# Attention weights scaled by ScalarE, output products regrouped over the heads of a tile, and forget gates in two passes, in a retention and forgetting-attention step

## The chip, the cores and the metric

The kernel runs on one core of a Trainium2 chip. The metric is the device time of one execution in microseconds (us); several executions of a kernel are compared by their median. TensorE (PE in the profile; its weight loads are PEld), VectorE (DVE), ScalarE (ACT), GpSimd (POOL) and SyncE (SP) each work through their own list of instructions in order and meet only through semaphores.

## What is computed

Two layers run over 1024 prompt tokens and 8 sample streams of 16 tokens (together 9 tiles of 128 tokens). Layer 0 is a retention layer. From its output come shared keys, values and one forget gate per head; layer 1 is attention over these keys with a decay F[t]-F[s], where F is the running sum of the logarithm of the gates. The two parts that matter here:

```python
k, v, f = jnp.split(h @ kv_w, [KV_W, 2 * KV_W], axis=-1)      # f: 8 columns
logf = jax.nn.log_sigmoid((f + kv_fb).astype(F32))
...
s = jnp.einsum('bqkgd,bskd->bkgqs', q, k) * (FOX_DH ** -0.5)
s = s + fq_ - fk[:, :, :, None, :]
s = jnp.where(kpos[None, :] <= qpos[:, None], s, -jnp.inf)
p = jax.nn.softmax(s, axis=-1)
o = jnp.einsum('bkgqs,bskd->bqkgd', p, v)
...
o = o.reshape(b, L, FOX_W) * jax.nn.silu(g)
return x + gate[:, None, :] * (o @ w_out)
```

## The kernel before

Every large matrix product is made in three passes: each float32 operand is split into a high part (a cast by ScalarE) and a low part (a subtraction by VectorE), and TensorE adds high by high, high by low and low by high in PSUM.

**Forget gates.** In the stage `trunk`, `forget` (line 1239) multiplies the 8 gate columns with 1152 tokens, in 3 groups of 384 tokens by 8 depth tiles. Each depth tile takes three passes, 72 matmuls of 128x384 in all. The stationary operand is a window of 128 columns of `wf_parts` (the high columns, then the low columns, with zeros around them), set so that the 8 results of group n land in the rows 32n to 32n+7. VectorE's `forget_rows` (L1643) then adds the bias, `forget_size` and `forget_gates` and two ScalarE functions make log f.

**The tail.** The function `tail` is layer 1's attention with its output projection. It runs over 9 steps: s = 0 is the tile of samples, s = 1 to 8 are the prompt tiles, and tile s attends to s blocks of 128 keys. Each step has 8 heads i = 0 to 7; a unit u = 8s + i is one head of one tile. One unit passes through all engines, two units ahead in its first half:

- TensorE makes the scores of unit u+2 (L2040) while it is at unit u.
- VectorE's `softmax(u+2)` adds the decays and finds the largest score (L2265, L2272, L2275); ScalarE's `exp(u+2)` (L2174) takes the exponential and its sum.
- VectorE's `over_sum(u+1)` (L2280) takes the reciprocal of the sum, and POOL's `normalise(u+1)` (L2222) multiplies the weights by it, in place.
- TensorE's `turn_weights(u)` (L2053) waits for that (`p_normed`) and transposes the blocks of weights, four to a PSUM bank. ScalarE casts a bank to `pT_hi` (L2190), VectorE subtracts to `pT_lo` (L2289).
- At every odd head, `values_of_pair` (L2080) multiplies values with the weights of two heads, once `pT_lo` is there; VectorE's `output_of_pair` (L2302) takes the result with its gate.

Between these lies work that prepares the next tile and finishes the last one. `extras` names what is transposed beside the weights: at heads 2 and 6 two halves of the next queries, at head 4 the next keys (`turn`, L2008; then `move` on ScalarE, L2138 and L2143, and `lower` on VectorE, L2320). These transposes and those of the weights share two PSUM banks in a fixed ring: the n-th transposed group waits until the group n-2 has been read by its last reader, which is `pT_lo` for weights and `lower` for queries and keys.

The output projection of tile s-1 is 16 products (`end`, L2089, three matmuls of 128x512 each: column halves c = 0 and 1, 8 heads each) that TensorE makes inside tile s. `COUNT` says how many at each head: 0, 2, 2, 2, 2, 2, 3, 3. They stand behind the extra transposes and ahead of `values_of_pair`. Their operands are the split outputs `oT_hi` (`high`, L2168) and `oT_lo` (`low_part`, L2343), made at the heads 0 and 1 of tile s. VectorE's `end_out_of` (L2354) takes each finished column half out of PSUM, at head 5 and at head 0 of the next tile, and POOL's `residual` (L2229) adds it to the input and stores it.

Of the kernel before, what the change touches and what calls it, by code (L numbers as in the profile page):

```python
# [29 lines left out]
P = 128  # L30
# [702 lines left out]
def trunk(pr, room, x_rows, weights, after):  # L733
# [15 lines left out]
    with ExitStack() as ctx:  # L749
# [51 lines left out]
        wf_parts = sb("wf_parts", [P, 2 * BR + 2 * KT * FH + P - FH], F32R)  # L801
# [318 lines left out]
        def _(pe):  # L1120
# [118 lines left out]
            def forget():  # L1239
                pe.wait_ge(wf_split, 2)  # L1240
                pe.wait_ge(scaled, T)
                pe.wait_ge(*kept[T - 1])
                for n in range(3):
                    for k in range(KT):
                        for m, (a, b) in enumerate(((0, hT_hi), (KT, hT_hi), (0, hT_lo))):
                            w0 = 2 * BR + (a + k) * FH - n * BR
                            ins = pe.matmul(ps_t[:, n // 2, n % 2, 0:NB3], wf_parts[:, w0:w0 + P], b[:, k, n * NB3:(n + 1) * NB3], start=k + m == 0, stop=k == KT - 1 and m == 2)
                ins.then_inc(f_done, 1)

            def logf_products():  # L1250

                pe.wait_ge(decay_in, 16 * 6)
                pe.wait_ge(ones_set, 2)
                pe.wait_ge(f_own, 3)
# [84 lines left out]
        def _(act):  # L1339
# [46 lines left out]
            for n in range(M0, N):  # L1386
# [38 lines left out]
                if m0 == 5 * T + 1:  # L1425
                    act.wait_ge(f_own, 6)
                    act.activation(f_abs[:, :], f_abs[:, :], ACT.Exp, scale=-1.0).then_inc(f_exp, 1)
                    act.wait_ge(f_exp, 1)
                    act.activation(f_abs[:, :], f_abs[:, :], ACT.Ln, bias=1.0).then_inc(f_exp, 1)
                if j == NG + 2 and t == 0:  # L1430
                    act.wait_ge(wf_clear, 1)
                    act.wait_ge(wf_in, 64)
                    act.copy(wf_parts[:, 2 * BR:2 * BR + KT * FH], wf[:, :]).then_inc(wf_split, 1)
# [105 lines left out]
        def _(dve):  # L1539
# [98 lines left out]
            def forget_rows():  # L1638

                dve.wait_ge(f_done, 1)  # L1640
                for b in range(3):
                    rows_of = slice(b * BR, b * BR + FH)
                    dve.tensor_scalar(f_sb[rows_of, :], ps_t[rows_of, b // 2, b % 2, 0:NB3], f_bias[rows_of, 0:1], None, ALU.add).then_inc(f_own, 1)  # L1643

            def forget_size():

                dve.wait_ge(f_own, 3)
                dve.tensor_scalar(f_abs[:, :], f_sb[:, :], -1.0, None, ALU.mult).then_inc(f_own, 1)
                dve.wait_ge(f_own, 4)
                dve.tensor_tensor(f_abs[:, :], f_abs[:, :], f_sb[:, :], ALU.max).then_inc(f_own, 1)  # L1650
                dve.wait_ge(f_own, 5)
                dve.tensor_scalar(f_sb[:, :], f_sb[:, :], 0.0, None, ALU.min).then_inc(f_own, 1)

            def forget_gates():

                dve.wait_ge(f_own, 6)
# [26 lines left out]
            for n in range(M0, N):  # L1683
# [76 lines left out]
                if j == NG + 2 and t == 0:  # L1760
                    dve.wait_ge(wf_split, 1)
                    dve.tensor_tensor(wf_parts[:, 2 * BR + KT * FH:2 * BR + 2 * KT * FH], wf[:, :], wf_parts[:, 2 * BR:2 * BR + KT * FH].bitcast(F32), ALU.subtract).then_inc(wf_split, 1)
# [3 lines left out]
def tail(pr, room):  # L1766
# [9 lines left out]
    COUNT = [0, 2, 2, 2, 2, 2, 3, 3]  # L1776
# [17 lines left out]

    ring = [("q", 0, 0), ("q", 0, 1), ("k", 0, 0), ("c", 0, 0), ("c", 1, 0), ("c", 2, 0)]
# [5 lines left out]
    for u in range(UNITS):  # L1801
        moves += [key for key in extras(u // FH, u % FH) if key[0] != "o"]
        if u // FH and u % FH < 2:
            moves.append(("h", u // FH, u % FH))
        if u % FH == 5 and u // FH + 1 < STEPS:
            moves.append(("v", u // FH + 1, 0))
    moves += [("h", STEPS, 0), ("h", STEPS, 1)]
# [3 lines left out]
    with ExitStack() as ctx:  # L1811
# [168 lines left out]
        def _(pe):  # L1980
# [118 lines left out]
            for u in range(UNITS):  # L2099
                s, i = divmod(u, FH)  # L2100
                turn_weights(u)
                if u + 2 < UNITS:
                    scores(u + 2)
                for key in extras(s, i):
# [3 lines left out]
                else:  # L2108
                    n0 = sum(COUNT[:i])
                    for c, h in ITEMS[n0:n0 + COUNT[i]]:  # L2110
                        if h == 0 and 2 * (s - 1) + c:
                            pe.wait_ge(end_out, 2 * (s - 1) + c)
                        end(s - 1, c, h, END)
                    if i % 2:
                        values_of_pair(u)
# [10 lines left out]
        def _(act):  # L2126
# [64 lines left out]

            for key in ring[0:5]:
# [20 lines left out]
            for x in range(2):  # L2213
                high(STEPS, x)

        @block.gpsimd
        def _(pool):
            def normalise(u):

                w = s_sb[:, u % 2, 0:blocks[u] * P]  # L2220
                pool.wait_ge(rec, u + 1)
                pool.tensor_scalar(w, w, mx[:, u % 3, 2:3], None, ALU.mult).then_inc(p_normed, 1)  # L2222

# [9 lines left out]
            for u in range(FH, UNITS):  # L2233
                s, i = divmod(u, FH)
                normalise(u)
                if s >= 2 and i == 2:
                    residual(s - 2, 1)
                if i == 7:
                    residual(s - 1, 0)
            residual(STEPS - 2, 1)  # L2240

        @block.vector
        def _(dve):
# [116 lines left out]
            for u in range(UNITS):  # L2360
                s, i = divmod(u, FH)
                if s and i == 5:
                    end_out_of(s - 1, 0, END)
                if s >= 2 and i == 0:
                    end_out_of(s - 2, 1, END)
# [6 lines left out]
                if s and i < 2:  # L2372
                    low_part(s, i)
                if u + 1 == UNITS:
                    end_out_of(STEPS - 2, 1, END)
                    low_part(STEPS, 0)
# [104 lines left out]
```

## Time and profile before

| | before |
|---|---|
| median of 3 runs | 1731.58 us (1730.63 to 1734.28) |
| the profiled execution, its time | 1734.45 us |
| its span, first to last instruction | 1732.6 us |
| busy PE / DVE / ACT / POOL | 1667.3 / 818.2 / 566.5 / 492.2 us |

The profile is of one execution. Matmuls are pipelined and the ends of their bars are modelled, so that a busy share near 100% does not mean that no time is lost: the starts of neighbouring matmuls show how fast they follow each other. Where an engine sat idle, the row says for how long and what ended the wait.

### The profile page before, as it was taken

The page shows a single profiled execution, that of the slowest core. Times are in us where ns is not written, and L with a number is a line of the kernel's source. Part 1 is how long each engine was busy: PE and PEld are TensorE (multiplying, and loading weights), DVE is VectorE, ACT ScalarE, POOL GpSimd, SP SyncE. Part 2 cuts the span into 40 slices and gives each one's busy share as a digit, 9 for nine tenths or more (in the row PEclk, how much of TensorE's full clock was granted, in tenths as well). Part 3 has the DMA queues.
Part 4 walks back from the last instruction along what each step waited for, and adds up shares of the span by engine and source line. Part 5 has one row for each costly group of instructions (what it writes and reads, how often), then busy time and mean ns, then how long its engine had stood idle before and what let it go on. Part 6 is the DMA issues. An engine that isn't in the chain of part 4 may idle for free.

```text
span 1732.6 us, 22111 instructions
## 1 busy us (share of the span) xinstructions
PE 1667.3 (96%) x8401; PEld 1330.4 (77%) x8401; DVE 818.2 (47%) x1657; ACT 566.5 (33%) x934; POOL 492.2 (28%) x565
## 2 busy tenths in 40 slices
PE   3999999999999999999999999999999998999998
PEld 2899997777876766667668888888788886787887
DVE  4664442212244454545543333665554015777774
ACT  4221121111133435444430223523322116444442
POOL 2111111211123434333322223414210001555553
PEclk9999999999999999999999999999999999999999
DMA  9545545563556767667663312231323725555441
GB/s 299 186 147 180 172 149 200 174 219 128 168 166 205 239 186 229 191 219 241 202 229 122 110 39 89 98 98 57 105 82 103 202 98 158 187 155 174 153 140 63
DMA packets 145338, 275.40 MB, mean 159 GB/s; under 512 B 18099, under 2 KB 64335, under 8 KB 145234
## 3 DMA queue, kind: packets, MB, share of 16 engines
q1 hardware_dynamic: 112450, 181.92, 33.3%
q0 software_dynamic: 32784, 92.08, 15.7%
q8 instruction: 67, 1.10, 0.3%
q14 instruction: 37, 0.30, 0.1%
HBM read 193.51 MB, written 80.43 MB: 158 GB/s over the span
## 4 chain that ended last, share of the span: by engine, by line
PE 79%; DVE 7%; ACT 3%; issue 3%; POOL 2%; DMA 2%; SPq 0%; DVEq 0%; POOLq 0%; ACTq 0%
PE trunk_ps L1133 28%; PE in_ps_o L537 12%; PE in_ps_o L533 11%; PE trunk_ps L1128 5%; PE tail_ps L2089 5%; PE trunk_ps L1176 3%; PE trunk_ps L1160 3%; PE tail_ps L2080 2%; PE tail_ps L2040 2%; DVE room L1573 1%; PE in_ps_o L558 1%; PE trunk_ps L1171 1%; PE tail_ps L2053 1%; POOL room L1443 1%; PE trunk_ps L1236 1%
## 5 line engine op out<-in xcount | busy, mean ns | idle before, releaser
L1133 PE MATMUL trunk_ps<-w_hi,hT_hi 128*128 128x512 f32 x880 | 361.2, 410 | 0.6 <-DVE w_lo L210 0.6
L1133 PE MATMUL trunk_ps<-w_hi,hT_lo 128*128 128x512 f32 x880 | 349.4, 397 | 0.0
L1133 PE MATMUL trunk_ps<-w_lo,hT_hi 128*128 128x512 f32 x880 | 347.5, 395 | 0.0
L1133 PEld LDWEIGHTS trunk_ps<-w_hi,hT_hi 128*128 128x128 f32 x880 | 165.6, 188 | 55.0 <-issue 17.5
L1133 PEld LDWEIGHTS trunk_ps<-w_lo,hT_hi 128*128 128x128 f32 x880 | 165.8, 188 | 42.8 <-issue 5.0
L1133 PEld LDWEIGHTS trunk_ps<-w_hi,hT_lo 128*128 128x128 f32 x880 | 165.6, 188 | 39.9
L210 DVE TENSOR_TENSOR w_lo<-w_raw,w_hi 128x1024 fp32r<-128x1024 f32 x76 | 96.5, 1271 | 116.5 <-ACT w_hi L198 111.2
L2222 POOL TENSOR_SCALAR tail_s_sb<-tail_s_sb,tail_mx 128x128 f32<-128x128 f32 (+7 forms) x64 | 110.3, 1724 | 138.9 <-DVE tail_mx L2280 138.9
L533 PE MATMUL in_ps_o<-hT_hi,w_hi 128*128 128x384 f32 x384 | 130.7, 340 | 0.4 <-DVE hT_lo L664 0.4
L533 PE MATMUL in_ps_o<-hT_hi,w_lo 128*128 128x384 f32 x384 | 129.2, 336 | 0.0
L533 PE MATMUL in_ps_o<-hT_lo,w_hi 128*128 128x384 f32 x384 | 129.2, 336 | 0.0
L537 PE MATMUL in_ps_o<-w_hi,hT_hi 128*128 128x512 f32 x288 | 114.4, 397 | 0.0
L537 PE MATMUL in_ps_o<-w_hi,hT_lo 128*128 128x512 f32 x288 | 114.3, 397 | 0.0
L537 PE MATMUL in_ps_o<-w_lo,hT_hi 128*128 128x512 f32 x288 | 113.3, 393 | 0.0
L1491 POOL TENSOR_TENSOR room<-room 128x512 f32<-128x512 f32 x36 | 46.0, 1276 | 223.8 <-ACT room L1383 223.8
L717 DVE TENSOR_TENSOR room<-in_ps_o,room 128x512 fp32r<-128x512 f32 x36 | 24.9, 691 | 159.1 <-ACT room L491 159.1
L1503 POOL TENSOR_TENSOR room<-room 128x512 f32<-128x512 f32 x36 | 51.5, 1431 | 135.9 <-DVE room L1697 135.9
L198 ACT CAST w_hi<-w_raw 128x1024 fp32r<-128x1024 f32 x80 | 83.4, 1043 | 9.6 <-DMA w_raw<-in_a_w_in 9.6
L2174 ACT ACTIVATE tail_s_sb<-tail_s_sb,tail_mx 128x256 f32<-128x256 f32 (+7 forms) x72 | 53.8, 747 | 96.0 <-DVE tail_mx L2275 91.3
L1581 DVE BATCH_NORM_STATS2 trunk_st<-trunk_ps 128x6 f32<-128x512 f32 x36 | 25.1, 698 | 120.2 <-PE trunk_ps L1176 108.7
L422 POOL DMA_DIRECT2D scratch_qkT<-room x48 | 26.0, 542 | 189.7 <-DVE room L708 160.0
L533 PEld LDWEIGHTS in_ps_o<-hT_hi,w_hi 128*128 128x128 f32 x384 | 72.2, 188 | 10.0 <-issue 7.3
(272 smaller groups left out, 3237.6 us busy)
## 6 DMA issues: line engine op xcount, KB each, us to landing
w_raw<-in_a_w_in SPq DMA_DIRECT2D x96, 256.0 KB, 3.6
room<-in_state_ret SPq DMA_DIRECT2D x64, 256.0 KB, 4.2
out_state_sample<-room POOLq DMA_DIRECT2D x64, 256.0 KB, 6.8
room<-in_b_ada_w SPq DMA_DIRECT2D x24, 512.0 KB, 6.8
scratch_qkT<-room POOLq DMA_DIRECT2D x48, 192.0 KB, 2.2
scratch_v_hi<-room POOLq DMA_DIRECT2D x36, 256.0 KB, 2.6
scratch_v_lo<-room POOLq DMA_DIRECT2D x36, 256.0 KB, 3.1
scratch_o<-room POOLq DMA_DIRECT2D x36, 256.0 KB, 3.2
```

The costliest lines, as they stand in the source:

```text
L198: act.copy(pr.w_hi[:, slot, sub * KS:(sub + 1) * KS, :], pr.raw[:, sub % 2]).then_inc(pr.hi_done, 1)
L210: dve.tensor_tensor(pr.w_lo[:, slot, sub * KS:(sub + 1) * KS, :], pr.raw[:, sub % 2], pr.w_hi[:, slot, sub * KS:(sub + 1) * KS, :].bitcast ...
L533: ins = pe.matmul(ps_o[:, bank(c, t), 0:NB3], w[:, s, k, w0:w0 + P], h[:, k, n * NB3:(n + 1) * NB3], start=k + m == 0, stop=k == KT - 1 an ...
L537: ins = pe.matmul(ps_o[:, bank(c, t), :], h[:, k, t * P:(t + 1) * P], w[:, s, k, :], start=k + m == 0, stop=k == KT - 1 and m == 2)
L1128: ins = pe.matmul(ps[:, bank, :], w[:, (C0 + j) % 2, k, f * P:(f + 1) * P], h[:, k, tok], start=k + m == 0, stop=k == KT - 1 and m == 2)
L1133: ins = pe.matmul(ps[:, bank, :], h[:, k, t * P:(t + 1) * P], w[:, (C0 + j) % 2, k, :], start=k + m == 0, stop=k == KT - 1 and m == 2)
L1160: ins = pe.matmul(ps[:, PS_U + a, :], k[:, a * P:(a + 1) * P], v[:, n % 2], start=m == 0, stop=m == 2)
L1176: ins = pe.matmul(ps[:, PS_O, :], q[:, a, :], state[:, a, :], start=False, stop=a == 1)
L1503: pool.tensor_tensor(x1[:, t, cols_], x1[:, t, cols_], tmp[:, :], ALU.add).then_inc(added, 1)
L2089: ins = pe.matmul(ps[:, bank, :], a, w[:, c, h, :], start=h + m == 0, stop=h == FH - 1 and m == 2)
L2174: act.activation(w, w, ACT.Exp, bias=mx[:, u % 3, 0:1], scale=-1.0, accum_out=mx[:, u % 3, 1:2]).then_inc(p_done, 1)
L2222: pool.tensor_scalar(w, w, mx[:, u % 3, 2:3], None, ALU.mult).then_inc(p_normed, 1)
```

## The change

Three things are changed.

1. `normalise` leaves POOL for ScalarE: an activation (Copy) with the reciprocal as its scale, right behind the casts of unit u. POOL keeps only the residual adds and their stores.
2. On TensorE the products `end` move ahead of the extra transposes of the same head, and `COUNT` is two lists: 0, 2, 3, 3, 3, 2, 3, 0 in tile 1, and 3, 2, 2, 1, 3, 2, 3, 0 from tile 2 on. For that the first half of the split outputs is made at head 7 of its own tile and the second half at head 0 of the next (`halves`), and `end_out_of` moves to the heads 4 and 7.
3. `wf_parts` holds the high and low columns of four depth tiles interleaved so that the low columns stand 32 columns behind the high ones: one pass over `hT_hi` and one over `hT_lo` make the products with both. The results of the low columns land 32 rows further down, and VectorE adds them in three more instructions.

```diff
@@ forget
-                        for m, (a, b) in enumerate(((0, hT_hi), (KT, hT_hi), (0, hT_lo))):
-                            w0 = 2 * BR + (a + k) * FH - n * BR
+                        for m, b in enumerate((hT_hi, hT_lo)):
+                            w0 = 2 * BR + k // 4 * 2 * BR + k % 4 * FH - n * BR
@@ forget_rows
+                dve.wait_ge(f_own, 3)
+                for b in range(3):
+                    rows_of = slice(b * BR, b * BR + FH)
+                    low_of = slice((b + 1) * BR, (b + 1) * BR + FH)
+                    dve.tensor_tensor(f_sb[rows_of, :], f_sb[rows_of, :], ps_t[low_of, b // 2, b % 2, 0:NB3], ALU.add).then_inc(f_own, 1)
@@ tail
-    COUNT = [0, 2, 2, 2, 2, 2, 3, 3]
+    COUNT = [[0, 2, 3, 3, 3, 2, 3, 0], [3, 2, 2, 1, 3, 2, 3, 0]]
+    def halves(s, i):
+        if s == 1 and i < 2 or s >= 2 and i == 0:
+            yield "h", s, i if s == 1 else 1
+        if s and i == 7:
+            yield "h", s + 1, 0
@@ tensor
                 if u + 2 < UNITS:
                     scores(u + 2)
+                if s:
+                    count = COUNT[min(s, 2) - 1]
+                    n0 = sum(count[:i])
+                    for c, h in ITEMS[n0:n0 + count[i]]:
+                        if h == 0 and 2 * (s - 1) + c:
+                            pe.wait_ge(end_out, 2 * (s - 1) + c)
+                        end(s - 1, c, h, END)
                 for key in extras(s, i):
                     turn(key)
                 if s == 0:
                     values_of_samples(u)
-                else:
...
-                        end(s - 1, c, h, END)
-                    if i % 2:
-                        values_of_pair(u)
+                elif i % 2:
+                    values_of_pair(u)
@@ scalar
+            def normalise(u):
+                w = s_sb[:, u % 2, 0:blocks[u] * P]
+                act.wait_ge(rec, u + 1)
+                act.activation(w, w, ACT.Copy, scale=mx[:, u % 3, 2:3]).then_inc(p_normed, 1)
...
                 weights_out(u)
+                if FH <= u + 1 < UNITS:
+                    normalise(u + 1)
                 for key in extras(s, i):
-                    if key[0] == "o":
-                        high(s, i)
-                    else:
+                    if key[0] != "o":
                         move(key)
-                if s >= 2 and i < 2:
-                    high(s, i)
+                for _, e, x in halves(s, i):
+                    high(e, x)
                 if i == 5 and s + 1 < STEPS:
                     move_values(s + 1)
                 if u + 2 < UNITS:
                     exp(u + 2)
@@ gpsimd
-            for u in range(FH, UNITS):
-                s, i = divmod(u, FH)
-                normalise(u)
-                if s >= 2 and i == 2:
-                    residual(s - 2, 1)
-                if i == 7:
-                    residual(s - 1, 0)
-            residual(STEPS - 2, 1)
+            for e in range(STEPS - 1):
+                for c in range(2):
+                    residual(e, c)
@@ vector
-                if s and i == 5:
+                if s and i == 4:
                     end_out_of(s - 1, 0, END)
-                if s >= 2 and i == 0:
-                    end_out_of(s - 2, 1, END)
+                if s and i == 7:
+                    end_out_of(s - 1, 1, END)
                 if u + 1 < UNITS:
                     over_sum(u + 1)
                 if s:
                     weights_low(u)
                 if u + 2 < UNITS:
                     softmax(u + 2)
-                if s and i < 2:
-                    low_part(s, i)
...
+                for _, e, x in halves(s, i):
+                    low_part(e, x)
```

## Rows read from the trace of the kernel before

**Rows 1.** The page, busy time of TensorE, share of the span, instructions.

```profile
PE 1667.3 (96%) x8401; PEld 1330.4 (77%) x8401; DVE 818.2 (47%) x1657; ACT 566.5 (33%) x934; POOL 492.2 (28%) x565
```

**Rows 2.** Who waited for whom, 1430 to 1733: total us, times, longest.

```profile
PEld tail_ps L2053 <- POOL tail_s_sb L2222: 18.2, 16, 2.3
...
PE tail_ps L2053 <- POOL tail_s_sb L2222: 13.3, 10, 1.9
...
PEld tail_ps L2008 <- DVE tail_pT_lo L2289: 2.7, 8, 0.5
```

**Rows 3.** Timeline of PE at head 1: start, us, instruction, idle before.

```profile
1481.90 0.44 PE L2053 MATMUL tail_ps<-ident,tail_s_sb 128*128 128x128 f32 x2 [1.63 <-POOL tail_s_sb L2222]
...
1677.70 0.39 PE L2040 MATMUL tail_ps<-tail_kT_hi,tail_qT_lo 128*128 128x512 f32 x1
...
1679.94 1.09 PE L2053 MATMUL tail_ps<-ident,tail_s_sb 128*128 128x128 f32 x8 [1.85 <-POOL tail_s_sb L2222]
```

**Rows 4.** Timelines of DVE and POOL ahead of the last of these.

```profile
1676.79 0.15 DVE L2280 RECIPROCAL tail_mx<-tail_mx 128x1 f32<-128x1 f32 x1
...
1677.04 2.84 POOL L2222 TENSOR_SCALAR tail_s_sb<-tail_s_sb,tail_mx 128x1024 f32<-128x1024 f32 x1 [3.75 <-DVE tail_mx L2280]
```

**Rows 5.** POOL by line and form, 1457 to 1718: busy us, mean ns.

```profile
L2222 POOL TENSOR_SCALAR tail_s_sb<-tail_s_sb,tail_mx 128x1024 f32<-128x1024 f32 x8 | 22.8, 2846 | 15.7 <-DVE tail_mx L2280 15.7
```

**Rows 6.** Line 1365, ScalarE Copy with a scale: ns min/median/max.

```profile
L1365 ACT ACTIVATE room<-room,trunk_stat x9: 1150/1152/1157, 1061.0 to 1114.3; 128x1024 f32<-128x1024 f32 x9
```

**Rows 7.** Timelines of PE, ACT and DVE, tile 7, heads 4 to 5.

```profile
1656.02 0.66 PE L2008 MATMUL tail_ps<-ident,room 128*128 128x128 f32 x4
1656.43 0.48 PE L2089 MATMUL tail_ps<-w_hi,tail_oT_hi 128*128 128x512 f32 x1
...
1656.71 0.59 ACT L2143 CAST tail_kT_hi<-tail_ps 128x512 fp32r<-128x512 f32 x1 [1.09 <-PE tail_ps L2008]
...
1657.91 0.60 PE L2053 MATMUL tail_ps<-ident,tail_s_sb 128*128 128x128 f32 x4
...
1657.92 0.69 DVE L2320 TENSOR_TENSOR last_keys<-tail_ps,tail_kT_hi 128x512 fp32r<-128x512 f32 x1
...
1658.66 0.55 PE L2053 MATMUL tail_ps<-ident,tail_s_sb 128*128 128x128 f32 x3 [0.15 <-DVE last_keys L2320]
```

**Rows 8.** ACT by line and form, 1430 to 1733: busy us, mean ns.

```profile
L2174 ACT ACTIVATE tail_s_sb<-tail_s_sb,tail_mx 128x512 f32<-128x512 f32 x8 | 5.8, 724 | 12.6 <-DVE tail_mx L2275 12.6
...
L2190 ACT CAST tail_pT_hi<-tail_ps 128x384 fp32r<-128x384 f32 x16 | 7.6, 476 | 1.3 <-PE tail_ps L2053 1.2
```

**Rows 9.** DVE by line and form, 1457 to 1718: busy us, mean ns.

```profile
L2354 DVE TENSOR_TENSOR room<-tail_ps,room 128x512 f32<-128x512 f32 x16 | 10.9, 682 | 0.8 <-PE tail_ps L2089 0.6
...
L2289 DVE TENSOR_TENSOR tail_pT_lo<-tail_ps,tail_pT_hi 128x384 fp32r<-128x384 f32 x16 | 8.8, 548 | 1.1 <-ACT tail_pT_hi L2190 0.9
```

**Rows 10.** Timeline of PE, tile 3, head 6: turned weights, scores, then queries.

```profile
1521.38 0.49 PE L2053 MATMUL tail_ps<-ident,tail_s_sb 128*128 128x128 f32 x3
...
1522.40 0.60 PE L2008 MATMUL tail_ps<-ident,room 128*128 128x128 f32 x4
```

**Rows 11.** Timelines of PE and DVE at the last head of all.

```profile
1711.07 1.09 PE L2053 MATMUL tail_ps<-ident,tail_s_sb 128*128 128x128 f32 x8 [0.55 <-POOL tail_s_sb L2222]
...
1712.39 1.29 DVE L2289 TENSOR_TENSOR tail_pT_lo<-tail_ps,tail_pT_hi 128x512 fp32r<-128x512 f32 x2 [2.46 <-ACT tail_pT_hi L2190]
```

**Rows 12.** Timeline of PE: first of 72 forget matmuls, first matmul behind them.

```profile
1160.33 0.52 PE L1247 MATMUL trunk_ps<-hT_hi,trunk_wf_parts 128*128 128x384 f32 x2
...
1172.94 0.40 PE L1133 MATMUL trunk_ps<-w_hi,hT_hi 128*128 128x512 f32 x1
```

**Rows 13.** Timeline of DVE behind the forget matmuls, 1158 to 1183.

```profile
1173.14 1.89 DVE L1643 TENSOR_SCALAR room<-trunk_ps,trunk_f_bias 8x384 f32<-8x384 f32 x3 [9.19 <-PE trunk_ps L1247]
1178.75 1.23 DVE L1632 TENSOR_TENSOR room<-room,mod_a 128x1024 f32<-128x1024 f32 x1 [3.71 <-PE trunk_ps L1133]
```

**Rows 14.** Busy time by stretch: us, PE, PEld, DVE, ACT, POOL, clock, DMA.

```profile
1477.50:1717.00 239.50, 224.78 (x1378) 193.95 (x1378) 173.53 (x503) 110.37 (x240) 133.75 (x86) 1.00 0.47 152
```

More of the change, by code:

```diff
@@ L800, in trunk @@
         wf = at(14848, KT * FH)
-        wf_parts = sb("wf_parts", [P, 2 * BR + 2 * KT * FH + P - FH], F32R)
+        wf_parts = sb("wf_parts", [P, 2 * BR + 2 * KT * FH + P], F32R)
+        wf_high, wf_low = (wf_parts[:, 2 * BR:2 * BR + 2 * KT * FH].rearrange("p (a e c) -> p a e c", a=2, e=2)[:, :, e] for e in range(2))
+        wf_pair = wf[:, :].rearrange("p (a c) -> p a c", a=2)
         f_bias = sb("f_bias", [FR, 1])
@@ L1244, in forget @@
                     for k in range(KT):
-                        for m, (a, b) in enumerate(((0, hT_hi), (KT, hT_hi), (0, hT_lo))):
-                            w0 = 2 * BR + (a + k) * FH - n * BR
-                            ins = pe.matmul(ps_t[:, n // 2, n % 2, 0:NB3], wf_parts[:, w0:w0 + P], b[:, k, n * NB3:(n + 1) * NB3], start=k + m == 0, stop=k == KT - 1 and m == 2)
+                        for m, b in enumerate((hT_hi, hT_lo)):
+                            w0 = 2 * BR + k // 4 * 2 * BR + k % 4 * FH - n * BR
+                            ins = pe.matmul(ps_t[:, n // 2, n % 2, 0:NB3], wf_parts[:, w0:w0 + P], b[:, k, n * NB3:(n + 1) * NB3], start=k + m == 0, stop=k == KT - 1 and m == 1)
                 ins.then_inc(f_done, 1)
@@ L1253, in logf_products @@
                 pe.wait_ge(ones_set, 2)
-                pe.wait_ge(f_own, 3)
+                pe.wait_ge(f_own, 6)
                 for t in range(T):
@@ L1425, in _ @@
                 if m0 == 5 * T + 1:
-                    act.wait_ge(f_own, 6)
+                    act.wait_ge(f_own, 9)
                     act.activation(f_abs[:, :], f_abs[:, :], ACT.Exp, scale=-1.0).then_inc(f_exp, 1)
@@ L1432, in _ @@
                     act.wait_ge(wf_in, 64)
-                    act.copy(wf_parts[:, 2 * BR:2 * BR + KT * FH], wf[:, :]).then_inc(wf_split, 1)
+                    act.copy(wf_high, wf_pair).then_inc(wf_split, 1)
         @block.gpsimd
@@ L1761, in _ @@
                     dve.wait_ge(wf_split, 1)
[L1762 removed]
+                    dve.tensor_tensor(wf_low, wf_pair, wf_high.bitcast(F32), ALU.subtract).then_inc(wf_split, 1)
 def tail(pr, room):
@@ L1802, in tail @@
         moves += [key for key in extras(u // FH, u % FH) if key[0] != "o"]
-        if u // FH and u % FH < 2:
-            moves.append(("h", u // FH, u % FH))
+        moves += halves(u // FH, u % FH)
         if u % FH == 5 and u // FH + 1 < STEPS:
             moves.append(("v", u // FH + 1, 0))
-    moves += [("h", STEPS, 0), ("h", STEPS, 1)]
+    moves.append(("h", STEPS, 1))
     moved = {key: n for n, key in enumerate(moves)}
@@ L2107, in _ @@
                     values_of_samples(u)
-                else:
[L2109 to L2112, printed above, removed]
-                        end(s - 1, c, h, END)
-                    if i % 2:
-                        values_of_pair(u)
+                elif i % 2:
+                    values_of_pair(u)
             pe.wait_ge(s_read, UNITS - 1)
@@ L2212, in _ @@
                     split_hi(pr, act, C0 + 1, 1, i // 2)
-            for x in range(2):
-                high(STEPS, x)
+            high(STEPS, 1)
         @block.gpsimd
         def _(pool):
[L2218 to L2222, printed above, removed]
             def residual(e, c):
@@ L2371, in _ @@
                     softmax(u + 2)
-                if s and i < 2:
-                    low_part(s, i)
-                if u + 1 == UNITS:
-                    end_out_of(STEPS - 2, 1, END)
-                    low_part(STEPS, 0)
+                for _, e, x in halves(s, i):
+                    low_part(e, x)
                 if s == 0:
```

8 lines of the change are left out of this document (4 added, 4 removed).

## The prediction

> **What bounds the kernel now.** I read the page first: TensorE is busy for 96% of the span [rows 1], so time can only be won by taking work from TensorE, or by filling moments in which it waits. The forget gates are a case of the first, the tail of the second. I read next, for the tail, who waited for whom: TensorE's transposes of weights waited for POOL's `normalise`, and a smaller time went to extra transposes that waited for a PSUM bank that VectorE had still to read [rows 2]. The timeline places the first kind: once in each of the tiles 2 to 8, at head 1, seven times, with 1.63 us idle in the first and 1.85 us in the last. The ends of matmuls are modelled, so I measure from start to start: the last score product starts at 1677.70, one product of this size takes about 0.25 us (six of them lie between 1656.43 and 1657.91), and the next transpose starts at 1679.94: 1.99 us are lost [rows 3, 7]. The idle column is short by 0.15 us, so the seven lie between 1.75 and 2.0 us and make about 13.1 us.
>
> The cause is in the order of the lists. At head 0 TensorE has no output product. VectorE, behind the last values of the old tile, first empties an output bank and takes the reciprocal at 1676.79, and POOL starts at 1677.04 and needs 2.84 us [rows 4]. The stretch of the tiles 2 to 8 shows the rest: of 239.5 us ScalarE is busy 110 us, POOL 134 us, VectorE 174 us, at a granted clock of 1.00, so no other engine is full [rows 14]. What counts is therefore latency: who stands behind whom.
>
> **The change part by part.** The sum is made against the profiled execution, whose own time is 1734.45 us (span 1732.6); the median of the runs lies 2.87 us lower.
>
> *Forget gates.* 72 matmuls take 1172.94 - 1160.33 = 12.61 us, 0.175 each [rows 12]. One of three passes goes, 24 matmuls: -4.2 us, and the next product follows without a wait. VectorE adds three instructions of 8x384; their nearest row is the three additions of the bias, 1.89 us together, behind 9.19 us of idle time and ahead of 3.71 us more [rows 13], so they are hidden. Without that cover they would cost 1.9 us.
>
> *Scaling on ScalarE.* POOL takes 2.85 us for 1024 columns [rows 5]; a ScalarE Copy of the same shape with its scale in a column takes 1.15 us [rows 6]. The eight shapes add some 50 us of work to ScalarE, by its exponentials of the same shapes; with 110 us of 239.5 it stays below 70%. I take the scaling itself as covered by TensorE's products from then on.
>
> *Three products at head 0.* A product is three matmuls, 0.74 us [rows 7]. Three are 2.2 us of work that TensorE has anyway, put where it lost 2.0 us. With a scaling that is 1.7 us shorter too, the seven waits should go: -13.1 us. At the very last head the wait for POOL, 0.55 us idle or 0.7 from start to start [rows 11], goes as well.
>
> *Extra transposes behind the products.* Rows 7 give the chain of such a transpose. It starts at 1656.02; ScalarE's cast starts 0.69 later and takes 0.59; VectorE's subtraction follows after 0.04 and takes 0.69; TensorE may go on 0.05 behind its end: 2.06 us in all. In tiles 5 to 7, whose weights fill two banks, the second bank of the next head's weights is the one that this transpose has to leave. In the kernel before two products (1.48 us) lie between, and TensorE still waits 0.15 us for `lower` [rows 7]. In the changed kernel nothing lies between but the transpose itself (0.41) and four blocks of weights (0.41): it waits 2.06 - 0.82 = 1.2 us. Three tiles with three extra transposes each: +10.8 us. The bounds are 0.9 (ScalarE starts 0.3 sooner) and 1.5 us each. In return the old waits of the extra transposes for their own bank (2.7 us by the idle time of weight loads [rows 2]) and the three small waits for `lower` (about 0.3 each from start to start) go; since idle time of a weight load lies partly under the matmul before, I count 3.0 for both.
>
> *No products at head 7, one at head 3.* Behind the extra transpose ScalarE's list has the cast of that transpose, then the exponential of unit u+2, then the casts of head 7's weights; VectorE's has `lower`, the emptied output bank, the reciprocal, then `pT_lo`. In tile 3, from the start of the transpose: 0.69 + 0.59 + 0.04, then on VectorE 0.69 + 0.68 + 0.15 + 0.55, less 0.08 overlap at each of three joints, and 0.05: 3.2 us until the values may start [rows 4, 7, 9]. TensorE comes there after 0.41 for the transpose and 1.02 for weights and scores [rows 10]: 1.43. It waits 1.75 us, at a place where three products stood before. For tiles 1, 2 and 4, whose casts and products both change with the width, I take the same: +7.0 us. In tiles 5 to 7 TensorE has already waited for `lower`; VectorE is done about 4.0 us behind the transpose (two subtractions take 1.29 [rows 11]), TensorE comes after 3.4 to 3.8: 0.4 each, +1.2 us.
>
> The same at head 3 of tiles 2 to 4, without the emptied bank: 0.69 + 0.59, exponential 0.72 and its sum 0.09, cast 0.48, subtraction 0.55, gaps 0.08 make 3.2 us [rows 7 to 9]; TensorE needs 1.43 and one product, 0.74: a wait of 1.0, +3.1 us. At head 5 two products leave 0.3: four tiles, +1.2 us. At head 0 of tiles 2 and 3 the products wait for `low_part`, which now stands behind a softmax that is late itself: I estimate +1.2 in all, between 0 and 2.4. At the last head no product covers the way to `pT_lo`: it ends at 1713.68, TensorE is free at about 1711.92 [rows 11]: +1.8 us. The emptied banks keep their waits, at head 4 in place of head 5; I count them equal.
>
> *Sum.* Gains: 13.1 + 0.7 + 3.0 + 4.2 = 21.0. Losses: 10.8 + 7.0 + 1.2 + 3.1 + 1.2 + 1.2 + 1.8 = 26.3. Net +5.3: 1739.8 us against 1734.45, which is 1736.9 us at the median of the runs.
>
> *The clock.* The granted clock stays 1.00 through waits of 2.0 us [rows 14], and no wait of the changed kernel is forecast longer, so nothing is added. The Trainium skill speaks against the change here: by "TensorE: Matmul & The Clock Gate", Part 1, a TensorE that has been idle gets only half of its pulses until it has worked again. No wait in these rows shows that.
>
> **The rivals.**
>
> *Faster: the way to `pT_lo` is covered.* The place is heads 3, 5 and 7. If the late casts don't stand behind the exponential (because ScalarE reaches the extra transpose sooner than the 0.69 us of rows 7) or the steps overlap more than by 0.08, the waits at the values (7.0 + 1.2 + 3.1 + 1.2) and at `low_part` (1.2) don't appear. Then 21.0 are won and 10.8 + 1.8 lost: -8.4, 1723.2 us. It decides if TensorE comes to the values of head 7 later than VectorE finishes, that is if the chain of 3.2 us is in truth below 1.4. Against it: each member has its row.
>
> *The same: gains and losses cancel.* With the waits for `lower` and at head 7 as worked out and those at heads 3 and 5 and at `low_part` covered, the net is -0.2: 1731.4 us.
>
> *ScalarE becomes the bound.* If the scaling delays the casts of weights at every even head, each of 32 pairs loses some tenths of a us. At the widest tile two casts (about 1.1 us) and the scaling (1.15) end 2.9 us behind the start of the transposes, while TensorE has transposes, scores and two products for about 3.7 us. I see no wait; 32 times 0.3 us on top of the forecast would give 1746.5 us.
>
> *The clock falls.* If TensorE ran at its lower level (1.2 GHz) for as long behind each of the new waits as the wait lasts, the new waits, 26 us, would cost half as much again: about 1750 us.
>
> **How the numbers follow.** This kernel's runs differ by about 0.2%, 3.5 us, so smaller changes can't be told from none. I give the forecast (net between 2 and 9 us, its own range 1733.5 to 1741) 0.58, the cancelling case 0.24, the faster case 0.12, ScalarE 0.04 and the clock 0.02. The forecast's lower end and the cancelling case share the 0.2% band. Slower by over 0.2%: 0.58; within 0.2%: 0.28; faster: 0.14. The range for 8 in 10 runs from 1726 (half of the faster case) to 1743 us (the upper bound of 1.5 us for each of nine waits and 2.4 us at `low_part`).
>
> **What would show it.** Right: the seven waits at head 1 are gone from the timeline; TensorE waits for VectorE's `lower` (line of L2320) nine times for 1.0 to 1.4 us in tiles 5 to 7; the first value product of head 7 in tiles 1 to 4 waits for `pT_lo` for 1.5 to 2 us, that of head 3 for about 1 us; ScalarE's scaling lasts 0.4 to 1.15 us; the forget matmuls end 8.4 us after they begin. Wrong: if TensorE waits for ScalarE's scaling, ScalarE is the bound; if the waits at the values are missing, the kernel is faster than I say; if `lower` is waited for at fewer than nine places, the largest loss was put too high.

## The result, and the profile of the changed kernel

| | before | changed |
|---|---|---|
| time, median of 12 runs of each, us | 1732.07 (1728.40 to 1734.72) | 1736.49 (1734.24 to 1742.79) |
| profiled execution: own time / span, us | 1734.45 / 1732.6 | 1742.79 / 1741.0 |
| mean granted clock in it | 0.997 | 0.996 |

The ratio is 1.0027, with a 95% interval from 1.0015 to 1.0039: 4.4 us slower, against a forecast of 1736.9 us. The profiled execution of the changed kernel is the slowest of its twelve. Its busy times, from the page:

```profile
PE 1665.9 (96%) x8377; PEld 1328.9 (76%) x8377; DVE 810.3 (47%) x1660; ACT 608.8 (35%) x998; POOL 381.1 (22%) x501
```

The work moved as the diff says: 24 matmuls fewer, 64 instructions more on ScalarE and fewer on POOL [rows 1]. That the time is longer with less work on TensorE must show in its waits. The view of who waited for whom, 1430 to 1741 (total us, times, longest):

```profile
PE tail_ps L2093 <- DVE tail_pT_lo L2297: 12.2, 13, 1.9
...
PE tail_ps L2066 <- DVE tail_qT_lo L2328: 6.9, 7, 1.2
...
PE tail_ps L2066 <- DVE last_keys L2328: 2.9, 3, 1.0
```

No wait for the scaling is among the large ones any more [rows 2]; three waits for VectorE stand in its place. Of the ten in the last two rows, one lies ahead of tile 1 and stood in the kernel before too. TensorE's timeline shows four places: head 7 of tile 3, an extra transpose of tile 7 with the weights behind it, head 1 of tile 8 (the last product of head 0, then the weights), and the last head.

```profile
1530.62 0.60 PE L2021 MATMUL tail_ps<-ident,room 128*128 128x128 f32 x4
...
1531.85 0.40 PE L2053 MATMUL tail_ps<-tail_kT_hi,tail_qT_lo 128*128 128x512 f32 x1
1533.83 0.35 PE L2093 MATMUL tail_ps<-tail_pT_hi,v_hi 128*128 128x256 f32 x1 [1.59 <-DVE tail_pT_lo L2297]
...
1678.05 0.60 PE L2021 MATMUL tail_ps<-ident,room 128*128 128x128 f32 x4
1678.49 0.60 PE L2066 MATMUL tail_ps<-ident,tail_s_sb 128*128 128x128 f32 x4
1680.05 0.55 PE L2066 MATMUL tail_ps<-ident,tail_s_sb 128*128 128x128 f32 x3 [0.96 <-DVE tail_qT_lo L2328]
...
1688.95 0.39 PE L2102 MATMUL tail_ps<-w_hi,oT_lo 128*128 128x512 f32 x1
1689.19 0.93 PE L2066 MATMUL tail_ps<-ident,tail_s_sb 128*128 128x128 f32 x7
...
1720.03 1.03 PE L2066 MATMUL tail_ps<-ident,tail_s_sb 128*128 128x128 f32 x8
1722.72 0.36 PE L2093 MATMUL tail_ps<-tail_pT_hi,v_hi 128*128 128x256 f32 x1 [1.65 <-DVE tail_pT_lo L2297]
```

At head 1 the weights follow the products without a gap, 0.24 us from start to start, where rows 3 have 1.85 us idle. Behind the extra transpose the second bank of weights waits 0.96 us; from start to start (1680.05 - 1678.49, less 0.44 for four transposes) 1.12 are lost. Nine of these stand in tiles 5 to 7, of 1.12 or 1.13 each. At head 7 of tile 3 the values wait; a score product takes 0.23, so 1.75 are lost. What ScalarE and VectorE did in that time:

```profile
1531.25 0.59 ACT L2152 CAST tail_qT_hi<-tail_ps 128x512 fp32r<-128x512 f32 x1 [1.81 <-PE tail_ps L2021]
1531.73 0.72 ACT L2188 ACTIVATE tail_s_sb<-tail_s_sb,tail_mx 128x512 f32<-128x512 f32 x1
...
1532.45 0.47 ACT L2204 CAST tail_pT_hi<-tail_ps 128x384 fp32r<-128x384 f32 x1
```

```profile
1531.87 0.69 DVE L2328 TENSOR_TENSOR tail_qT_lo<-tail_ps,tail_qT_hi 128x512 fp32r<-128x512 f32 x1 [1.46 <-ACT tail_qT_hi L2152]
1532.48 0.68 DVE L2362 TENSOR_TENSOR room<-tail_ps,room 128x512 f32<-128x512 f32 x1
1533.08 0.15 DVE L2288 RECIPROCAL tail_mx<-tail_mx 128x1 f32<-128x1 f32 x1
1533.14 0.54 DVE L2297 TENSOR_TENSOR tail_pT_lo<-tail_ps,tail_pT_hi 128x384 fp32r<-128x384 f32 x1
```

Read the two lists together: ScalarE idles 1.81 us for the extra transpose, and then both lists run without a pause until `pT_lo`. The transpose starts at 1530.62, the values at 1533.83: 3.21 us, against the 3.2 of the forecast's chain.

The forget gates, on TensorE and on VectorE:

```profile
1160.68 0.34 PE L1249 MATMUL trunk_ps<-hT_hi,trunk_wf_parts 128*128 128x384 f32 x1
...
1169.10 0.39 PE L1135 MATMUL trunk_ps<-w_hi,hT_hi 128*128 128x512 f32 x1
...
1169.30 1.89 DVE L1645 TENSOR_SCALAR room<-trunk_ps,trunk_f_bias 8x384 f32<-8x384 f32 x3 [5.00 <-PE trunk_ps L1249]
1171.23 1.72 DVE L1650 TENSOR_TENSOR room<-room,trunk_ps 8x384 f32<-8x384 f32 x3
```

They take 8.42 us in place of 12.61 [rows 12], and the next product follows at once.

The forecast said that the granted clock stays at 1.00 in the tail. In this execution it doesn't. Two stretches (us, PE, PEld, DVE, ACT, POOL, clock, DMA):

```profile
1458.70:1461.60 2.90, 2.90 (x11) 2.25 (x10) 0.30 (x2) 0.00 (x0) 0.00 (x0) 0.54 0.05 18
1482.20:1485.30 3.10, 3.10 (x9) 2.38 (x9) 1.76 (x8) 1.54 (x4) 0.00 (x0) 0.51 0.72 224
```

Both lie right behind waits. The first stands behind the wait of 1.89 us for the first product of tile 1, which the kernel before reached in two shorter waits (first row the changed kernel, then the kernel before):

```profile
1458.17 0.79 PE L2102 MATMUL tail_ps<-w_hi,tail_oT_hi 128*128 128x512 f32 x1 [1.89 <-DVE oT_lo L2351]
...
1460.77 0.66 PE L2008 MATMUL tail_ps<-ident,tail_o 128*128 128x128 f32 x4 [0.29 <-DVE room L2332]
...
1462.14 0.50 PE L2089 MATMUL tail_ps<-w_hi,tail_oT_hi 128*128 128x512 f32 x1 [0.72 <-DVE oT_lo L2343]
```

The second fall stands at head 0 of tile 2, after 1.89 and 0.72 us idle within 2 us. In both TensorE is busy throughout at its lower level (1.2 GHz), and loses 2.90 x 0.46 + 3.10 x 0.49 = 2.9 us. Two more falls, near 497 and 893 us, stand in both profiles alike (0.66 over 5 us at each), which is why the table has a mean below 1.00 for the kernel before too; they drop out of the difference.

### The profile page after: what moved, and what is told of

The parts are those of the page before. It is cut to its first block, busy times and chain, and to the rows that moved or that the text cites. A ratio compares the mean times of both kernels' runs of the same rounds, so it can differ in the third digit from the quotient of the medians.

```text
span 1741.0 us, 22064 instructions
## 1 busy us (share of the span) xinstructions
PE 1665.9 (96%) x8377; PEld 1328.9 (76%) x8377; DVE 810.3 (47%) x1660; ACT 608.8 (35%) x998; POOL 381.1 (22%) x501
## 4 chain that ended last, share of the span: by engine, by line
PE 81%; DVE 6%; ACT 3%; issue 3%; DMA 2%; POOL 1%; SPq 0%; DVEq 0%; POOLq 0%
PE trunk_ps L1135 28%; PE in_ps_o L537 12%; PE in_ps_o L533 11%; PE tail_ps L2102 6%; PE trunk_ps L1130 5%; PE tail_ps L2093 3%; PE trunk_ps L1178 3%; PE trunk_ps L1162 3%; PE tail_ps L2053 2%; PE tail_ps L2066 1%; DVE room L1575 1%; PE in_ps_o L558 1%; PE trunk_ps L1173 1%; POOL room L1445 1%; PE trunk_ps L1238 1%
## 5 line engine op out<-in xcount | busy, mean ns | idle before, releaser
L1493 POOL TENSOR_TENSOR room<-room 128x512 f32<-128x512 f32 x36 | 46.0, 1277 | 223.6 <-ACT room L1385 223.6
L1505 POOL TENSOR_TENSOR room<-room 128x512 f32<-128x512 f32 x36 | 51.6, 1433 | 135.9 <-DVE room L1704 135.9
L2242 POOL TENSOR_TENSOR room<-room 128x512 f32<-128x512 f32 x16 | 20.6, 1287 | 261.4 <-DVE room L2362 261.4
L484 ACT COPY room<-in_ps_o 128x384 f32<-128x384 f32 x48 | 22.8, 480 | 153.1 <-PE in_ps_o L533 146.5
L491 ACT CAST room<-in_ps_o 128x512 fp32r<-128x512 f32 x32 | 18.8, 587 | 160.6 <-PE in_ps_o L537 160.6
```

The costliest lines, as they stand in the source:

```text
L1493: pool.tensor_tensor(o_t, o_t, g_t[:, :], ALU.mult).then_inc(gated, 1)
L1505: pool.tensor_tensor(x1[:, t, cols_], x1[:, t, cols_], tmp[:, :], ALU.add).then_inc(added, 1)
```

## The experiments

The theory (A): the parts gain what was forecast (the forget gates, the waits at head 1), and TensorE's new order loses more, because an extra transpose behind the products starts ScalarE's and VectorE's lists late. Rivals: the scaling on ScalarE itself costs (B); the products' distribution over the heads costs, not the order within a head (C); the clock costs (G). The letters D, E and F are rivals of single runs and are explained in what was expected of them.

**Each part alone.** `forget_only` is the kernel before with the new forget gates; `act_only` the kernel before with this edit; `forget_act` both.

```diff
+                act.wait_ge(rec, u + 1)
+                act.activation(w, w, ACT.Copy, scale=mx[:, u % 3, 2:3]).then_inc(p_normed, 1)
...
                 weights_out(u)
+                if FH <= u + 1 < UNITS:
+                    normalise(u + 1)
...
-                pool.wait_ge(rec, u + 1)
-                pool.tensor_scalar(w, w, mx[:, u % 3, 2:3], None, ALU.mult).then_inc(p_normed, 1)
```

> The kernel before with the forget gates in two passes and nothing else changed. Theory (24 matmuls of 0.175 us leave TensorE, VectorE's three further additions are hidden): 1732.07 - 4.2 = 1727.9 us. Rival (the saving is taken back in the trunk, by a wait of TensorE behind the forget matmuls or by VectorE's longer list): 1732 us.

> The kernel before with the scaling of the weights on ScalarE and nothing else changed. Theory A (the loss of the changed kernel comes from the new order of TensorE's list, and the scaling alone is a gain): the seven waits at head 1 shrink by 0.6 to 1.7 us each, as ScalarE's copy is that much shorter than POOL's, in all some 9 us less: 1723 us. Rival B (the scaling on ScalarE is itself what costs, because the casts of weights stand behind it): 1732 us or more, up to 1742.

> The kernel before with the scaling on ScalarE and the forget gates in two passes, the output products and extra transposes in their old places. Theory A: the sum of the two parts alone, 1732.07 - 4.2 - 9 = 1719 us, which is faster than both kernels. Rival B (the scaling costs): 1728 us or more.

Beside 1732.53 us of the kernel before: 1729.31 us, ratio 0.9978 (0.9969 to 0.9988), for the forget gates; 1728.65, 0.9980 (0.9971 to 0.9990), for the scaling; 1723.94, 0.9956 (0.9943 to 0.9969), for both. All three are faster, so rival B falls. But the scaling alone gave 3.9 us where 9 were expected. Why shows at head 1 in `act_only`: of tile 8 on TensorE and on VectorE, then of tile 2 on both:

```profile
1675.85 0.33 PE L2053 MATMUL tail_ps<-ident,tail_s_sb 128*128 128x128 f32 x1 [0.38 <-ACT tail_s_sb L2196]
...
1680.53 0.36 PE L2080 MATMUL tail_ps<-tail_pT_hi,v_hi 128*128 128x256 f32 x1 [0.79 <-DVE tail_pT_lo L2286]
```

```profile
1677.23 0.69 DVE L2340 TENSOR_TENSOR oT_lo<-tail_o,tail_oT_hi 128x512 fp32r<-128x512 f32 x1
1678.62 0.16 DVE L2277 RECIPROCAL tail_mx<-tail_mx 128x1 f32<-128x1 f32 x1 [0.70 <-ACT tail_s_sb L2174]
1679.09 1.29 DVE L2286 TENSOR_TENSOR tail_pT_lo<-tail_ps,tail_pT_hi 128x512 fp32r<-128x512 f32 x2 [0.31 <-ACT tail_pT_hi L2190]
```

```profile
1481.53 0.68 DVE L2340 TENSOR_TENSOR oT_lo<-tail_o,tail_oT_hi 128x512 fp32r<-128x512 f32 x1
...
1482.31 0.47 PE L2089 MATMUL tail_ps<-w_hi,tail_oT_hi 128*128 128x512 f32 x1 [0.82 <-issue]
```

The seven waits shrink from 13.1 to 5.8 us, but TensorE, earlier by that much, now waits at the same head for what the long wait had covered: for the split outputs in the tiles 2 to 6 (0.3 to 1.0 us each; in tile 2 `oT_lo` ends 0.10 us before the product starts) and for `pT_lo` in the tiles 5 to 8 (0.3 to 1.0 us each), some 5 us in all. Here a removed wait was worth only the distance to the next one.

**The order alone, and the order undone.** `order_only` is the kernel before with this exchange, `keys_first` the changed kernel with the reverse one:

```diff
                     scores(u + 2)
-                for key in extras(s, i):
-                    turn(key)
...
                         end(s - 1, c, h, END)
+                for key in extras(s, i):
+                    turn(key)
```

> The kernel before with one exchange in TensorE's list: the output products of each head stand ahead of its extra transposes. Number of products for each head, scaling on POOL and forget gates as before. Theory A (the late transposes alone make the waits for lower): nine waits of 1.1 us in tiles 5 to 7 come, 10.1 us, the old waits for a bank, 3 us, go, and head 3 with its two products waits 0.2 us: 1732.07 + 7.7 = 1739.8 us. Rival C (the loss comes from where the products stand by head, none at head 7 and one at head 3, and the order within a head costs little): 1730 to 1734 us.

> The changed kernel with one exchange in TensorE's list: the extra transposes stand ahead of the output products again, as in the kernel before. Theory A (the extra transposes behind the products make nine waits for lower, 10.1 us, and push ScalarE's and VectorE's lists late, which makes the waits at heads 3, 5 and 7, 12.1 us): the nine waits go, those at heads 3 and 5 too, of those at head 7 some 0.4 us each stay for VectorE's emptied bank, and the old waits for a bank, 3 us, come back: about 1719 us. Rival C (the waits at head 7 come from the missing products, not from the late transposes): 10.1 us go and 3 come back: about 1729.5 us. Rival B (the scaling costs): 1736 us.

`order_only` took 1748.87 us beside 1733.61, ratio 1.0094 (1.0078 to 1.0109): the loss is there without any other part of the change, against rival C, and twice what was expected. The waits of TensorE in it, as above:

```profile
PE tail_ps L2053 <- DVE tail_qT_lo L2320: 7.0, 7, 1.2
...
PE tail_ps L2089 <- DVE room L2354: 5.0, 4, 1.5
...
PE tail_ps L2053 <- DVE last_keys L2320: 2.9, 3, 1.0
```

The nine waits came as forecast, 10.1 us from start to start. What was missed is the middle row: `end_out_of` (room, L2354) stands on VectorE at head 5 behind `lower` of head 4's keys, and with that late, the next half's first product waits 1.0 to 1.7 us in tiles 1 to 4, 5.6 us against 1.6 in the kernel before. In its profile the clock also fell once, behind the wait of 1.85 us at head 1 of tile 8, for 1.6 us of loss (0.56 over the 3.9 us from 1688.09 on).

`keys_first` took 1720.76 us beside 1732.53, ratio 0.9934 (0.9922 to 0.9947): some 16 us less than the changed kernel by one exchange, and faster than both kernels. Beside `forget_act`, on the same chip, it is 3.2 us lower (1723.94 to 1720.76): these two differ by the products' new distribution over the heads, with the split outputs and emptied banks that go with it, and their profiles by 3.0 us (spans 1722.5 and 1719.5). So this part of the change gains on balance too; it is the order within a head that loses. Its waits, and head 7 of tile 3 again, in the timelines of VectorE, ScalarE and TensorE:

```profile
PE tail_ps L2093 <- DVE tail_pT_lo L2297: 6.0, 10, 1.7
...
PE tail_ps L2066 <- DVE tail_qT_lo L2328: 1.3, 2, 1.2
```

```profile
1519.95 0.69 DVE L2362 TENSOR_TENSOR room<-tail_ps,room 128x512 f32<-128x512 f32 x1 [0.23 <-PE tail_ps L2102]
...
1520.28 0.48 ACT L2204 CAST tail_pT_hi<-tail_ps 128x384 fp32r<-128x384 f32 x1 [0.31 <-PE tail_ps L2066]
...
1520.79 0.56 DVE L2297 TENSOR_TENSOR tail_pT_lo<-tail_ps,tail_pT_hi 128x384 fp32r<-128x384 f32 x1
...
1521.49 0.36 PE L2093 MATMUL tail_ps<-tail_pT_hi,v_hi 128*128 128x256 f32 x1 [0.55 <-DVE tail_pT_lo L2297]
```

ScalarE now waits for the weights and not the weights for ScalarE. Of 1.75 us at this place 0.71 are left.

**By tiles.** `wide_first` and `narrow_first` put the extra transposes ahead of the products in one group of tiles alone (the diff is that of `wide_first`; in `narrow_first` the condition is s < 5); `after_again` is the changed kernel once more, on the same chip.

```diff
+                if s >= 5:
+                    for key in extras(s, i):
+                        turn(key)
                 if s:
...
-                for key in extras(s, i):
-                    turn(key)
+                if not (s >= 5):
+                    for key in extras(s, i):
+                        turn(key)
```

> The changed kernel with the extra transposes ahead of the output products in tiles 5 to 8 alone; tiles 1 to 4 keep the changed order. Theory A (each wait belongs to the late transpose of its own head): the nine waits for lower go, 10.1 us, some 2.4 us of small waits for a bank and at head 7 come back, the waits of tiles 1 to 4 stay: 1736.5 - 7.7 = 1728.8 us. Rival F (the gain of keys_first came from the narrow tiles, and the wide tiles lose elsewhere what they save on lower): 1733 us or more.

> The changed kernel with the extra transposes ahead of the output products in tiles 1 to 4 alone; tiles 5 to 8 keep the changed order. Theory A: the waits at heads 3 and 5 of tiles 1 to 4 go, 3.6 us, those at head 7 shrink from 7.2 to 2.8 us, those for the emptied bank at head 4 by 1.4 us, the nine waits for lower stay: 1736.5 - 9.4 = 1727.1 us. Rival G (the changed kernel loses some 3 us more to falls of TensorE's clock behind its waits in tiles 1 and 2, as in its profiled execution): 1724 us or less.

> The changed kernel itself, profiled once more. Theory A (the loss is made of waits that stand in every execution): the same waits to 0.1 us each, a time of 1736.5 us whether the granted clock falls in the tail or not. Rival G (the falls of the clock in the tail, at 1458 and 1482, belong to the kernel): the clock falls behind the same two waits again.

The changed kernel took 1738.19 us beside 1732.43, ratio 1.0034 (1.0021 to 1.0047). `wide_first` took 1731.83, ratio 0.9995 (0.9981 to 1.0010), and `narrow_first` 1728.78, 0.9976 (0.9964 to 0.9987). Against the changed kernel on that chip these are -6.4 us (expected -7.7) and -9.4 (expected -9.4), together the 16 of `keys_first`: the two groups of waits are additive. By its own time `wide_first` lies 3 us above its forecast, just outside the interval, and between theory A and rival F; its profile holds one stretch of lower clock, behind the waits at head 7 of tile 1 and head 0 of tile 2. The timelines decide: each kept the waits of its own tiles to 0.1 us, and those of the other tiles are, the clock aside, as in `keys_first`, which is theory A; rival F falls.

For the clock, two stretches of the second profile of the changed kernel:

```profile
1456.90:1459.80 2.90, 2.90 (x11) 2.21 (x10) 0.30 (x2) 0.00 (x0) 0.00 (x0) 0.53 0.00 0
1480.00:1483.60 3.60, 3.57 (x9) 2.83 (x10) 2.21 (x10) 1.84 (x5) 0.03 (x1) 0.53 0.64 217
```

It fell behind the same two waits, as rival G said. But the loss isn't made of it. In the first series one of the twelve executions of the changed kernel has a mean granted clock of 1.000, which leaves no room for such a stretch, and took 1735.27 us, 3.2 over the median of the kernel before. At an equal clock the difference is larger: on the chip of `after_again` its three executions at 0.999 took 1735.68 to 1736.55 us, the seven of the kernel before at 0.999 or 1.000 took 1728.34 to 1731.42. That is some 6 us, close to what the waits alone add up to (5.7, in the table below).

**Which engine scales.** `pool_scaling` is `keys_first` with the scaling on POOL again.

> The kernel keys_first with the scaling of the weights back on POOL; the residual sums stand behind the scalings of heads 1 and 5 on POOL. Theory A (the waits at head 1 went because of the three products at head 0, 2.1 us of cover for a scaling that came 2.0 us late, so ScalarE isn't needed for it): 0.7 us come back at the last head, the rest stays: 1721 to 1722.5 us. Rival D (the scaling on ScalarE is what removed them): 3 us or more come back, 1724 us or more. Rival B (the scaling on ScalarE costs, by the casts of weights that stand behind it): under 1719 us.

It took 1722.50 us, ratio 0.9941 (0.9927 to 0.9954), which can't be told from `keys_first`. Its waits for the scaling, three in all with the last head's 0.55 us:

```profile
PE tail_ps L2066 <- POOL tail_s_sb L2233: 1.3, 3, 0.6
```

The other two, 0.52 and 0.26 us, stand at the start of tile 1, and none at head 1 of the tiles 2 to 8. So the three products at head 0 removed those waits; with them in place ScalarE isn't needed for it, and rival D falls.

**What is left at head 7.** `bank_late` moves `end_out_of(s - 1, 1, END)` behind `weights_low(u)` at head 7 of `keys_first`; `head7_one` also takes one product from head 6 to head 7; `head7_wide` does both in tiles 4 to 8 alone. The diff is the second step of `head7_one`.

```diff
-    COUNT = [[0, 2, 3, 3, 3, 2, 3, 0], [3, 2, 2, 1, 3, 2, 3, 0]]
+    COUNT = [[0, 2, 3, 3, 3, 2, 2, 1], [3, 2, 2, 1, 3, 2, 2, 1]]
```

> The kernel keys_first with VectorE's emptying of the second output bank at head 7 behind the subtraction of the weights instead of ahead of it. The values at head 7 still wait 0.4 to 0.8 us in each of the tiles 2 to 8, 4.5 us in all. Theory C (head 7 has no product to cover the way from the weights to pT_lo; in the trace of keys_first VectorE's subtraction waits for ScalarE's cast in five of the seven tiles): 0.4 us go, 1720.4 us. Rival E (the emptied bank ahead of the subtraction is what is late): the waits go, 1716.5 us.

> The kernel bank_late with one output product more at head 7 and one less at head 6. Theory C (the missing product is what leaves the values at head 7 waiting): 0.70 us of cover at each of the seven places, 4.3 us, and at the last head 1.82 - 0.7 = 1.1 us stay; softmax stands some 0.7 us later behind the emptied bank, which may cost up to 2 us: 1715.8 to 1718 us. Rival E: no change against bank_late.

> The kernel keys_first with the edit of head7_one in tiles 4 to 8 alone (one product at head 7 in place of one at head 6, the output bank emptied behind the subtraction); tiles 1 to 3 as in keys_first. Theory C with the price that bank_late showed (the late emptied bank delays the split of the outputs, which only the narrow tiles 2 to 4 wait for at head 0): four waits at head 7 and part of the last go, 2.4 us, some 1 us comes back at other heads, none at head 0: 1719.4 us. Rival: the split is waited for in the wide tiles too, 1721 us or more.

`bank_late` took 1723.06 us, 0.9948 (0.9935 to 0.9960); `head7_one` 1721.54, 0.9933 (0.9920 to 0.9945); `head7_wide` 1720.51, 0.9929 (0.9910 to 0.9948). None can be told from `keys_first`. Two rows of waits of `head7_one`, and one of `bank_late` with a stretch of VectorE's list ahead of it:

```profile
PE tail_ps L2102 <- issue: 3.4, 3, 1.8
...
PE tail_ps L2093 <- DVE tail_pT_lo L2297: 2.5, 5, 1.0
```

```profile
1475.72 0.47 PE L2102 MATMUL tail_ps<-w_hi,tail_oT_hi 128*128 128x512 f32 x1 [1.56 <-issue]
...
1472.76 0.68 DVE L2362 TENSOR_TENSOR room<-tail_ps,room 128x512 f32<-128x512 f32 x1
...
1473.99 1.02 DVE L2283 CUSTOM_DVE_ANT_0 tail_s_sb<-tail_s_sb,room,tail_mx 128x128 f32<-128x128 f32 x1
...
1474.94 0.68 DVE L2351 TENSOR_TENSOR oT_lo<-tail_o,tail_oT_hi 128x512 fp32r<-128x512 f32 x1
```

In `bank_late` the values of head 7 still wait (4.2 us in the tiles 1 to 7, 4.5 in `keys_first`; what was expected has the tiles 2 to 8 for it): theory C, not the emptied bank. `issue` in the first row means that the view names no releaser; in the list the wait ends with `oT_lo`, at 1475.62. With a product there, those waits go to under 0.3 us each; but the bank emptied later pushes `low_part` (oT_lo), and head 0 of the tiles 2 to 4 waits for it: 0.9 us in `keys_first`, 3.3 in `bank_late`, 3.9 in `head7_one`. `head7_wide` avoids that, but waits for `pT_lo` at head 1 of the tiles 5 to 7 instead (0.3 to 0.5 us each); from the first weights of tile 1 to the last head's values its profile takes 248.68 us, that of `keys_first` 248.82, which is too little to time.

## Why the prediction was right, point by point

Terms of the sum as lost from start to start in the profile of the changed kernel, us (the distance between the starts of two neighbouring matmuls, less what the first one takes where nothing waits; gains are what the kernel before lost there):

| term | forecast | measured |
|---|---|---|
| seven waits at head 1; last head's POOL wait | -13.1; -0.7 | -13.1; -0.7 |
| waits for old bank and `lower` | -3.0 | -2.8 |
| forget gates | -4.2 | -4.2 |
| nine waits for `lower` | +10.8 | +10.1 |
| head 7, tiles 1 to 4; 5 to 7 | +7.0; +1.2 | +7.2; +1.3 |
| head 3; head 5 | +3.1; +1.2 | +2.9; +0.7 |
| head 0, `low_part` | +1.2 | +0.9 |
| last head, `pT_lo` | +1.8 | +1.8 |
| emptied bank; start of tile 1; head 3 of tile 8 | 0 | +0.5; +0.2; +0.9 |
| granted clock | 0 | +2.9 |
| sum | +5.3 | +8.6 |

The profiled executions differ by 8.3 us, which the last column explains to 0.3 us. At the median the difference was 4.4 and 5.8 us in two series, closer to the sum without the clock, +5.7. That the time was met to 0.4 us is partly luck: the waits that the forecast missed add 1.6 us, the other sizes take off 1.2 on balance, and the twelve executions themselves spread over 8.6 us.

- *Forget gates.* Right: 8.42 us, and `forget_only` gave 3.2 us of the 4.2, within its interval (2.1 to 5.4).
- *Three products at head 0.* Right in size. What the text added, that the shorter scaling helps, isn't needed: `pool_scaling` is as fast. And had the scaling been moved alone, it would have bought 3.9 us, not the shrinkage of the waits.
- *Extra transposes behind the products; head 7.* Right in place, number and size. The chain's steps were each a row of before, and only their order was new, but for one: the 0.04 us between the cast and the subtraction stand in no row (in rows 7 VectorE starts 0.62 behind the cast, since it is busy); in the changed kernel it is 0.03, at 1531.87. Head 3 of tile 8 was left out: there, too, one product stands where two stood, and 0.9 us are lost.
- *"I count them equal"* of the emptied banks was wrong by 0.5 here; in `order_only` the same waits grew by 4.0, since there the instruction stands behind `lower` on VectorE and is as late as `lower`.
- *The clock.* The step "no wait of the changed kernel is forecast longer, so nothing is added" failed. The first product of tile 1 waited 1.89 us in one piece where it was 0.72 and 0.29 in two pieces before, and the clock fell behind it in both profiles (but not in that of `wide_first`, with the same wait). The rival's price, half of all new waits, was far too high: two stretches of 3 us out of 26 us of new waits. These are traces of two executions out of 24, so how often the clock falls there stays open.
- *The rivals.* The cancelling case needed heads 3 and 5 and `low_part` covered; they lost 2.9, 0.7 and 0.9 us. Faster (covered `pT_lo`) is what `keys_first` made true, by another order. ScalarE as the bound: the scaling lasts 0.40 to 1.16 us by width, and no wait for it beyond 0.4 us appears.

## What to carry to other kernels

On an engine that works through a list, place first what starts the longest chain on other engines (here a transpose that ScalarE and VectorE have to copy), and put work that nobody waits for (the products) behind it as cover. When a wait is filled with work taken from elsewhere, look at the place that it was taken from: three products at head 0 won 13 us, and their absence at head 7 with the late transposes cost 8.5. A shorter instruction in a chain is worth only the distance to the next thing that TensorE waits for.

## What the runs showed of the hardware

The same waits bring a fall of TensorE's clock in one execution and none in another. The wait of 1.85 us at head 1 of tile 8 passes at 1.00 in the kernel before [rows 3, 14]; in `order_only` the same wait of 1.85 us has a fall behind it. At the first products of tile 1 `keys_first`, `narrow_first` and `head7_one` all wait 0.72 us and a little before; the granted clock stays 1.00 in the first and falls in the other two, for some 3 us in which TensorE is busy (0.59 over 2.9 us in `narrow_first`). In `wide_first` the wait of 1.89 us at the first product of tile 1, behind which it fell in both profiles of the changed kernel, passes at 1.00. The Trainium skill says in "TensorE: Matmul & The Clock Gate", Part 1, that TensorE gets half of its pulses after it has been idle until it has worked again. These traces agree with the half (0.51 to 0.54) and with the return behind work (TensorE is busy throughout these stretches); why one wait passes without a fall and the same or a shorter one doesn't, no run here explains.

VectorE's instruction of L2283 takes 0.35 us in nearly all of its executions and 1.02 at 1473.99 in `bank_late`, where POOL's addition of L2242 runs from 1473.59 for 1.27 us. It stands ahead of `oT_lo` in the list, and is a part of the wait at head 0. The kernel before shows more of it (there L2275, and L2229 for the addition), with POOL's scaling for comparison:

```profile
1670.44 2.85 POOL L2222 TENSOR_SCALAR tail_s_sb<-tail_s_sb,tail_mx 128x1024 f32<-128x1024 f32 x1
1672.68 0.35 DVE L2275 CUSTOM_DVE_ANT_0 tail_s_sb<-tail_s_sb,room,tail_mx 128x128 f32<-128x128 f32 x1
...
1684.31 1.29 POOL L2229 TENSOR_TENSOR room<-room 128x512 f32<-128x512 f32 x1
...
1684.34 1.41 DVE L2275 CUSTOM_DVE_ANT_0 tail_s_sb<-tail_s_sb,room,tail_mx 128x128 f32<-128x128 f32 x1
```

The scaling, which reads one tensor, still runs for 0.61 us when VectorE's instruction has started, and that keeps its 0.35. The addition reads two tensors: VectorE's instruction ends 0.15 us behind it. Of its 56 executions in the kernel before 12 take 1.10 to 1.47 us, each beside an addition; beside the scaling alone none is longer than 0.35. In the changed kernel, whose additions begin earlier against VectorE's list, three take 0.51 to 0.78 us.
